# GpSimd forms the diagonal matrices of D in the middle of a mixer step instead of at its end

## What was changed

The call of `diag(v)` moves, in GpSimd's stream, from behind `stb(v, 3)` to behind `xd(v, 1)`, ahead of `stb(v, 1)`. Nothing else is changed: the same instructions with the same waits, on the same tiles.

```diff
@@ -1906,7 +1906,7 @@
                     xcb(u)
                 if vp:
                     xd(v, 1)
-                if vp:
+                    diag(v)
                     stb(v, 1)
                 merge_slot(i, 4)
                 if v is not None:
@@ -1917,7 +1917,6 @@
                     yrg(v)
                 if vp:
                     stb(v, 3)
-                    diag(v)
                 if u is not None:
                     if i < 3:
                         cast_mixer(ci)
```

## The program it belongs to

```python
y_diag = jnp.einsum('bcijgr,bcjgrp->bcigrp', w, x)          # inside a chunk
y_off = jnp.einsum('bcign,bcgrpn->bcigrp', C, s_in) * jnp.exp(acs)[..., None]   # from the state
y = (y + p['ssd_d'][:, None] * xh).reshape(b, l, SSD_INNER) * jax.nn.silu(z.astype(f32))
def step(s, inp):
    cs, cd = inp
    return cd[..., None, None] * s + cs, s                   # the state, chunk by chunk
```

## Where the time went without the edit

| what | value |
|---|---|
| median of 3 runs | 3295.77 us (3291.84 to 3486.43) |
| the profiled execution | 3308.91 us |
| its span, slowest core (core 2) | 3307.9 us |
| spans of the 8 cores | 3275.3 to 3307.9 us |
| busy, share of the span | PE 71%, DVE 44%, ACT 40%, POOL 25% |
| chain that ended last, by engine | PE 52%, DVE 14%, DMA 13%, issue 8%, POOL 6%, ACT 5% |
| mixer, 705 to 2232 us: busy us | PE 1035.34, DVE 964.64, ACT 892.18, POOL 606.10 |
| mixer, 705 to 2232 us: granted clock | 0.82 |

### One profiled run, no edit

The page is one execution under the profiler, slowest core; times in us unless marked ns, Lnnn a source line. Parts: engine busy times, 40 slices in busy tenths (PEclk is TensorE's granted clock), DMA queues, the critical chain, the costliest instruction groups (busy, mean ns, idle before and its releaser), DMA issues.

```text
span 3307.9 us, 49206 instructions; the slowest of 8 cores (3275.3 to 3307.9 us)
## 1 busy us (share of the span) xinstructions
PE 2336.7 (71%) x14378; PEld 1250.8 (38%) x14378; DVE 1454.1 (44%) x2435; ACT 1328.5 (40%) x2625; POOL 822.2 (25%) x1375
## 2 busy tenths in 40 slices
PE   3879898835664777666786677757835444999998
PEld 1334344423332434333443344433434332444444
DVE  0122232226775666566665666664445511222222
ACT  1122222225665565555665556655622112212211
POOL 2111221314443444424433333441200000000000
PEclk9979899967877888888888888878967656999999
DMA  7976654987443445423334232225579336111111
GB/s 131 154 112 89 109 96 71 107 140 113 82 112 74 87 109 126 125 71 115 111 98 115 80 112 86 98 104 183 172 214 251 101 134 209 46 45 64 45 36 45
DMA packets 297152, 361.43 MB, mean 109 GB/s; under 512 B 126758, under 2 KB 226094, under 8 KB 295436
## 3 DMA queue, kind: packets, MB, share of 16 engines
q1 hardware_dynamic: 140108, 293.73, 27.9%
q0 software_dynamic: 156784, 64.56, 18.8%
HBM read 368.34 MB, written 101.19 MB: 142 GB/s over the span
## 4 chain that ended last, share of the span: by engine, by line
PE 52%; DVE 14%; DMA 13%; issue 8%; POOL 6%; ACT 5%; SPq 1%; DVEq 1%; another core or an unknown queue 1%; POOLq 0%; ACTq 0%
PE bank L403 9%; PE bank L406 9%; PE bank L450 9%; PE bank L430 6%; PE bank L601 3%; DVE arena L1319 3%; DMA arena<-sss 2%; DVE arena L1363 2%; PE bank L580 2%; PE bank L615 2%; PE bank L593 2%; PE bank L587 2%; DMA arena<-xp 1%; DMA arena<-wu 1%; DMA arena<-xms 1%
## 5 line engine op out<-in xcount | busy, mean ns | idle before, releaser
L1319 DVE SCALAR_TENSOR_TENSOR arena<-arena 128x512 f32<-128x512 f32 (+1 forms) x600 | 462.2, 770 | 289.1 <-ACT arena L938 220.4
L450 PE MATMUL bank<-arena 128*128 128x512 bf16 (+1 forms) x1920 | 448.5, 384 | 104.8 <-DMA arena<-xms 82.0
L403 PE MATMUL bank<-arena 128*128 128x512 bf16 x1408 | 348.7, 392 | 55.2 <-ACT arena L837 22.6
L1290 DVE TENSOR_TENSOR arena<-arena,bank 128x512 bf16<-128x512 f32 x176 | 121.1, 688 | 552.3 <-PE bank L406 548.6
L430 PE MATMUL bank<-arena 128*128 128x512 bf16 (+1 forms) x1496 | 334.1, 383 | 26.0 <-DMA arena<-wd 18.3
L406 PE MATMUL bank<-arena 128*128 128x512 bf16 x1408 | 339.3, 385 | 0.0
L885 ACT ACTIVATE arena<-bank 128x512 f32<-128x512 f32 x176 | 105.1, 597 | 526.2 <-PE bank L403 526.2
L532 PE MATMUL bank<-arena 128*128 128x128 bf16 x256 | 48.6, 242 | 351.2 <-POOL arena L1786 289.7
L450 PEld LDWEIGHTS bank<-arena 128*128 128x128 bf16 x1920 | 173.4, 107 | 296.3 <-issue 178.5
L935 ACT ACTIVATE arena<-bank 128x512 f32<-128x512 f32 (+1 forms) x200 | 104.0, 520 | 437.5 <-PE bank L450 361.3
L430 PEld LDWEIGHTS bank<-arena 128*128 128x128 bf16 (+1 forms) x1496 | 145.9, 99 | 204.8 <-issue 39.4
(11 more groups left out here) (247 smaller groups left out, 4124.8 us busy)
## 6 DMA issues: line engine op xcount, KB each, us to landing
arena<-uscr SPq DMA_DIRECT2D x160, 512.0 KB, 4.1
arena<-mscr SPq DMA_DIRECT2D x80, 640.0 KB, 4.5
arena<-x SPq DMA_DIRECT2D x48, 512.0 KB, 4.4
arena<-xp SPq DMA_DIRECT2D x32, 512.0 KB, 6.6
x<-arena SPq DMA_DIRECT2D x32, 512.0 KB, 5.0
o_sss<-arena SPq DMA_DIRECT2D x16, 1024.0 KB, 6.8
uscr<-win POOLq DMA_DIRECT2D x48, 256.0 KB, 7.1
arena<-w2s SPq DMA_DIRECT2D x22, 512.0 KB, 8.9
```

Of the source, the lines that this page charges most:

```text
L403: ins = pe.matmul(pg[:, :], F["WG"][j][:, k, o:o + 128], F["XNT"][:, k, :], start=k == 0, stop=k == 7)
L450: ins = pe.matmul(p[:, 0:t.T], slot[:, k * 256 + off:k * 256 + off + 128], X[:, k, 0:t.T], start=k == 0, stop=k == 7)
L1290: v.tensor_tensor(out=F["HT"][:, fc, :], in0=F["SG"][fc % 2], in1=BANK[2 * (fc % 2) + 1][:, :], op=ALU.mult).then_inc(*DVEd.up(("ht", ph, ...
L1319: v.scalar_tensor_tensor(out=xc[:, 0:T_], in0=wk[:, kk * sh:kk * sh + T_], scalar=PF[:, base + kk:base + kk + 1], in1=xc[:, 0:T_], op0=ALU ...
```

## Forecast, written ahead of the run

Everyone was taken to wait at a step's start for a chain beginning with GpSimd's diagonals. Gain 147 us at starts less 28 in tails is 119: 3295.8 - 119 = 3177 us, range 3135 to 3225.

## On the chip

The edit saved 4.5% of the run time.

The change makes the kernel faster: 0.9547 of the time before, with a 95% interval of 0.9519 to 0.9575, or about 149 us less than 3294. The median of its four runs is 3199.59 us and mixes in two in which the cores of one die ran at a lower granted clock; the ratio leaves those out, and the other two took 3143.26 and 3146.14 us. In a later, longer comparison the same kernel gave 0.9569 (0.9549 to 0.9588), median 3146.08 us.

The account below looks back on a forecast made before the run.

Parts of the forecast that it names:

- The start of an ordinary step: Taps start 1.7 us after the last state addition instead of 7.74: 6.0 us gained in each of 23 steps, 138 us.
- Which steps: Of 32 prompt step ends, 23 gain 6.0 us, six gain 0, three gain 3 us each; sum 147 us.
- The six tied ends: Four step ends waiting for other activations and two for a next tile's merge weights: gain 0.
- The late copy: Second state copy, behind the moved diagonals, comes 0.6 to 0.7 us later in ten one-column merge steps.
- The slowing of VectorE by contention: GpSimd's moved diagonals slow VectorE's work beside them in a step's tail: 0.8 to 0.9 us of delay.
- The loss of the tail: Late copy and slowed VectorE cost 1.4 us in 10 steps and 0.95 in 22, less 7 us back: 28 us.
- the lower bound: Tail loss of 7 us, if nothing is slowed and only the 10 copies are late.
- The steps with two merge columns: Counted among the 23 ordinary steps, with a gain of 6.0 us each at the start.
- more than the start: Rival: TensorE's faster matmuls and lead, and closed VectorE gaps, give one more us in 23 steps; 3146 us, chance 0.13.
- Signs foretold: Profile signs, including: L532's wait under 60 us, `xms` and `mscr` waits up some 10 each, L1786 ending 3 to 4.5 behind L1811.
- Full exclusion: Rival: GpSimd and VectorE take turns throughout the moved work, tail grows 3.1 us a step; 3241 us, chance 0.06.
- The projection held by its bank: Rival: bank free only at the last state addition's end, so 2.4 us gained in 23 steps; 3260 us, chance 0.04.

Follow-up runs that it names:

- e3: The changed kernel, but TensorE's first product with the diagonals also waits for the unit's fourth state copy: 0.9758 of before, 3214.6 and 3217.2 us.
- e4: The changed kernel, with SyncE's store of a step's state moved behind the loads for the next step: 0.9339 of before, 3074.6 to 3080.1 us.
- e8: The kernel before, with a second forming of the diagonals at the new place; the old one stays and TensorE waits for it: 1.0048 of before.
- e1: The changed kernel, with each unit's diagonals formed twice in a row at the new place: 0.9809 of before, 3225.9 to 3236.3 us.
- e10: The changed kernel, with diagonals formed for the first unit alone and used by all, in more rounds: 0.9532 of before, median 3133.14 us.
- e6: The changed kernel, with two tiles of diagonals in turns, formed at the start of a step: 0.9550 of before.
- e11: The changed kernel with two tiles of diagonals in turns, formed at the start of a step, measured again: 0.9543 of before.

## Looking back

### Why the prediction was right, and where it missed

- *The start of an ordinary step, 6.0 us.* Right in size and in mechanism: S + 7.74 became S + 1.57 behind one-column steps and S + 1.83 behind the others, where S + 1.7 was worked out; only the first unit's came out at S + 4.40. e3 puts the wait back and takes the start to S + 4.88.
- *Which steps.* The 23 ordinary ends gained 135.5 us net of their tails. The eight others between the first and the last S gained 13 where I had put 6; the ninth, into the sample units, had been given 3 and lies behind the last S, where the taps came 2.9 us sooner. The six tied ends were put at 0 and gave about 4 together, the two with an output projection 9 in place of 6. e4 shows what they are tied to.
- *The late copy, 0.6 to 0.7 us in ten steps.* Right: 0.76, and 0.98 in e8.
- *The slowing of VectorE by contention, 0.8 to 0.9 us a step: this is the term that failed.* It should have cost some 28 us in 32 steps, less the 7 that come back at the step's end, and was not there. The loss of the tail was put at 28 us and is about 8. The 22 steps without a late copy lost next to nothing: from L1811's end to S 11.3 us became 11.2 in steps without a merge, and 14.6 became 14.4 in two-column steps. The term was sized from the earlier trace rows, one long GpSimd instruction beside three taps. Six short ones behave otherwise: it is GpSimd that waits. In the rows above L1786 takes 0.58 once and 0.43 once, and in two-column steps more, as the last section shows, while the taps beside them stay at 2.46. All diagonals together keep GpSimd busy for 97.8 us where it was 71.7, which is 0.8 us a step: the size that was foretold, on the other engine. So the lower bound, 7 us, would have been the value to take. (The working also slips: with 0.8 to 0.9 us and a copy 0.6 to 0.7 late, the two kinds of step would lose 1.5 and 0.85 us, not 1.4 and 0.95; the sum hardly moves.) One trace of the term there is: in three of the steps tied to `xms`, VectorE's first state addition came 0.4 us later behind L1811, and S 0.2.
- *The steps with two merge columns, 6.0 us taken, 7.65 found.* Six times 1.65 is 10 us. I had this as the rival "more than the start" at 0.13, and its 3146 us is nearest to what the runs show: in the time that rival came true, and in its cause by half, as TensorE's head start counts, 1.6 us of it, and its clock does not (e3). TensorE is the engine that is last in such a step. Before, it stood 7.50 us ahead of L532 there; now it does not stop. Before and after:

```profile
1655.33 0.27 PE L532 MATMUL bank<-arena 128*128 128x128 bf16 x1 [7.50 <-POOL arena L1786]
```

```profile
1539.62 0.61 PE L546 MATMUL bank<-idb,arena 128*128 128x128 bf16 x8
...
1540.17 0.22 PE L532 MATMUL bank<-arena 128*128 128x128 bf16 x1
...
1540.51 1.89 PE L450 MATMUL bank<-arena 128*128 128x512 bf16 x8
```

- *The sum from S to S.* Starts as predicted, 23 x 6.0 + 6 = 144; + 7 of the eight others, + 10 of the two-column steps, less 6 of the tail (eight of the ten late copies lie in the 23 steps, the other two are already in the 13 of the others) is 155. The table has 148.5. Of the 6 to 7 us between them 3 are the steps without a merge, which gained 5.5 each and not 6.0, most of it by the late start of the first unit. Another 4 to 5 are a term that the prediction did not have: in the ten one-column steps the time from the taps to L1811's end grew from 24.5 to 24.9 us. GpSimd's L1819, which waits for ScalarE, comes sooner against VectorE's third row of taps, and these lose more. Before and after:

```profile
1278.49 1.05 POOL L1819 TENSOR_TENSOR arena<-arena 128x512 f32<-128x512 f32 x1 [3.89 <-ACT arena L1012]
```

```profile
1277.04 3.05 DVE L1319 SCALAR_TENSOR_TENSOR arena<-arena 128x512 f32<-128x512 f32 x3
```

```profile
1196.99 1.04 POOL L1819 TENSOR_TENSOR arena<-arena 128x512 f32<-128x512 f32 x1 [2.40 <-ACT arena L1012]
```

```profile
1197.03 3.42 DVE L1319 SCALAR_TENSOR_TENSOR arena<-arena 128x512 f32<-128x512 f32 x3
```

- *Signs foretold.* The wait at L532 was to fall under 60 us and fell to 73.6: GpSimd needs 3.5 us for the diagonals there and not 2.94, and 26 times half a microsecond is about the difference. It costs nothing, as the projection is not late. The waits for `xms` and `mscr` were to grow by 10 us each; the four of `xms` grew by 7.9 in the mean, the two longest of `mscr` are now 12.2 and 8.2. L1786 ends 3.5 us behind L1811, between the 3 and 4.5 foretold. L450's new wait for L1367 (40.3 us, 24 times) is the bank that VectorE gives back with the second state addition; the prediction had worked out that it would be free in time, and the projection does end before the GELU.
- *The rivals.* Full exclusion (3241 us) is ruled out by e8 and e1: the tail does not grow by 3.1 us but by 1 in ten steps and next to nothing in the rest. The projection held by its bank until S did not occur. e10 leaves some 12 us, give or take 8, for all that the diagonals still cost.

What stays open: how much the diagonals at the step's start are worth, between nothing and 9 us, and why the first unit's taps start at S + 4.40 in every kernel with the diagonals out of the way.

### What to carry to other kernels

When the longest chain of a step begins with the last work of an engine that has idle time earlier in the step, move that work into the idle time, and size what it then delays by that idle time: as far as it reaches the cost is near nothing, beyond it nearly each microsecond is a microsecond of the step (e1). Measure that idle time in the kernel as it will be: at the start of a step it was 3.5 us after the change and not 7 (e6, e11). Then ask which steps will not gain: those that wait for a transfer issued behind a store in the same in-order queue keep their length until the load goes ahead of the store, which here gave another 66 us. A wait's length is no measure of its price: TensorE's went from 351 to 74 us, and 149 came back.

### What the runs showed of the hardware

Who loses when GpSimd and VectorE work side by side depends on which instruction is under way. Three taps take 2.48 us alone and 4.00 beside L1811, which lasts 1.89 us: there VectorE loses. Beside the six short instructions of the diagonals, with some 0.15 us between them, the same taps lose nothing and GpSimd's take longer. In a two-column step of the kernel after:

```profile
1532.06 0.57 POOL L1784 CAST arena<-arena 128x128 bf16<-128x128 f32 x1
1532.77 0.84 POOL L1786 TENSOR_TENSOR arena<-arena 128x128 bf16<-128x128 f32 x1
```

```profile
1531.73 2.46 DVE L1319 SCALAR_TENSOR_TENSOR arena<-arena 128x512 f32<-128x512 f32 x3 [1.64 <-ACT arena L938]
...
1532.58 1.60 DVE L1319 SCALAR_TENSOR_TENSOR arena<-arena 128x512 f32<-128x512 f32 x2
```

The second of these rows is the second and third tap of the same three, in a narrower view; one tap takes 0.75 us. Alone the two instructions of GpSimd take 0.29 and 0.43 us. L1786 now has a mean of 592 ns, where the trace of before has 427:

```profile
L1786 POOL TENSOR_TENSOR arena<-arena 128x128 bf16<-128x128 f32 x64 | 37.9, 592 | 9.6 <-POOL arena L1784 0.4
```

The Trainium skill, SBUF — State Buffer, "Who interferes with whom", says that whichever of the two instructions began first keeps the other out until it is done. The traces agree to about 0.2 us: L1811 had begun first and the tap beside it waited; here each tap had begun first, and GpSimd's instructions lost 0.28 and 0.41 us. The 0.2 us are the third tap's: it begins at 1532.58 + 1.60 - 0.75 = 1533.43, before L1786 ends by its row at 1533.61, and loses nothing. The taps leave only 0.1 us between them; that this is why they keep their turn beside short instructions is my reading, which no run here isolates.

VectorE does lose beside longer GpSimd instructions elsewhere too: three taps beside L1819 and the instruction behind it took 3.05 and 3.42 us, and L1382, 0.42 us alone, took 1.45 and 1.96 beside L1811.

TensorE's eight matmuls at a step's start take 3.57 us in the one-column step, after it has stood 2.00 us and before that 2.71; the granted clock from 1500 to 1504 us was 0.50 there, the lower of its two levels (1.2 GHz). They take 1.89 us in the two-column step, where nothing came between and the granted clock was 1.00 (2.4 GHz). The granted clock of the whole span rose from 0.846 to 0.868 with the shorter standing. By e3 that goes along with the gain and is not its source.
